# Cross-attention of the samples: four column groups, one for each head, inside the prompt's blocks

### What does this kernel compute?

```python
def cross_attn(h, kv, wq, wo):
    B, T = h.shape[:2]
    q = (h @ wq).reshape(B, T, X_HEADS, X_HD) * (X_HD ** -0.5)
    s = jnp.einsum('bqhd,bmhd->bhqm', q, kv[:, :, 0].astype(q.dtype)).astype(jnp.float32)
    p = jax.nn.softmax(s, axis=-1).astype(q.dtype)
    o = jnp.einsum('bhqm,bmhd->bqhd', p, kv[:, :, 1].astype(q.dtype)).reshape(B, T, X_HEADS * X_HD)
    return o @ wo
```

### What does the change do?

Head h of the samples gets PSUM partitions 32h to 32h + 31, row b of them for sample b, so that scores and values are 256 columns wide on 128 partitions. Four products in a row go to four column groups. Weights stand in own columns of zeroed tiles, which one strided copy fills. Samples' scores, softmax and values are placed between the prompt's blocks, and stay in one scalar unit.

On TensorE:

```diff
-                    for c in range(DC):
-                        ins = mm(keys[0:32, 0:MEM], QXP[:, b * DC + c, :], mk[:, b % 2, c, :], start=(b == 0 and c == 0),
-                                 stop=(b == NB - 1 and c == DC - 1))
...
+                    for c in range(2):
+                        for h in range(NH):
+                            ins = mm(keys[32 * h:32 * h + 32, 0:MEM], QXP[:, b, 2 * h + c, :], mk[:, b % 2, 2 * h + c, :],
+                                     start=(b + c == 0), stop=(b == NB - 1 and c == 1))
+                ins.then_inc(sem(f"slot_free{s}"), 1)
...
+                    for t in range(2):
+                        for h in range(NH):
+                            ins = mm(keys[32 * h:32 * h + 32, 512:512 + MEM], XST[:, b, t, h, :], mv[:, b % 2, t, h * MEM:(h + 1) * MEM],
+                                     start=(b + t == 0), stop=(b == NB - 1 and t == 1))
+                ins.then_inc(sem(f"slot_free{s}"), 1)
...
+            scores(0)
+            scores(1)
+            pe.wait_ge(sem("qxp_ready"), due("qxp_ready"))
+            sample_scores(0)
+            sample_scores(1)
+            turn_probs(0)
+            values(0)
+            scores(2)
+            sample_scores(2)
+            sample_scores(3)
+            turn_probs(1)
+            values(1)
+            scores(3)
             pe.wait_ge(sem("xs_probs"), due("xs_probs"))
-            pe.wait_ge(sem("vector_unit_free"), due("vector_unit_free"))
-            u = take_unit["vector"]()
             for t in range(2):
-                ins = nc.tensor.transpose(u[:, t * 32:(t + 1) * 32], XS[:, t * P:(t + 1) * P], ident[0:32, 0:32])
-            ins.then_inc(sem("vector_unit_ready"), 1)
+                ins = nc.tensor.transpose(keys[:, t * P:(t + 1) * P], XS[:, t * P:(t + 1) * P], ident[:, :])
+            ins.then_inc(sem("samples_turned"), 1)
+            turn_probs(2)
+            values(2)
             pe.wait_ge(sem("xs_T"), due("xs_T"))
...
-                for t in range(2):
-                    for lo in (0, 512):
-                        ins = mm(u[0:32, lo:lo + 512], XST[:, 2 * b + t, :], mv[:, b % 2, t, lo:lo + 512],
-                                 start=(b + t == 0), stop=(b == NB - 1 and t == 1))
...
+            sample_values(0)
+            sample_values(1)
+            turn_probs(3)
+            sample_values(2)
+            sample_values(3)
+            values(3)
             pe.wait_ge(sem("xo_ready"), due("xo_ready"))
...
+            for c in range(2):
+                ins = nc.tensor.transpose(keys[:, c * P:(c + 1) * P], XO[:, c * P:(c + 1) * P], ident[:, :])
+            ins.then_inc(sem("samples_turned"), 1)
```

On DVE (ScalarE follows the same order):

```diff
-            for b in range(NB):
-                for h in range(4):
-                    ins = V.tensor_copy(QXP[:, b * DC + 2 * h:b * DC + 2 * h + 2, 4 * b + h], QX[:, 2 * h:2 * h + 2, S + b])
...
+            V.tensor_copy(own_columns, QX[:, :, S:T].rearrange("p c b -> p b c")).then_inc(sem("qxp_ready"), 1)
...
+            keys = key_units[l]
+            shift_scores(0)
+            shift_scores(1)
+            scale_probs(0)
+            read_values(0)
+            shift_scores(2)
+            scale_probs(1)
+            samples_used(sampled[8 * l + 3])
+            V.tensor_reduce(small[:, 104:105], keys[:, 0:MEM], AX, ALU.max, negate=True).then_inc(sem("sample_shifted"), 1)
...
+            read_values(1)
+            dve.wait_ge(sem("sample_exp"), due("sample_exp"))
+            V.reciprocal(small[:, 105:106], small[:, 105:106]).then_inc(sem("vector_steps"), 1)
...
+            V.tensor_scalar(XS, XS, small[:, 105:106], None, ALU.mult).then_inc(sem("xs_probs"), 1)
...
+            V.memset(XST[:, :, :, :, :], 0.0).then_inc(sem("vector_steps"), 1)
...
+            shift_scores(3)
+            dve.wait_ge(sem("samples_turned"), due("samples_turned"))
+            V.tensor_copy(own_columns, keys[:, 0:MEM].rearrange("p (x r) -> p r x", r=32)[:, 0:NB, :]).then_inc(sem("xs_T"), 1)
...
+            scale_probs(2)
+            read_values(2)
+            scale_probs(3)
+            samples_used(sampled[8 * l + 7])
+            V.tensor_copy(XO, keys[:, 512:512 + MEM]).then_inc(sem("xo_ready"), 1)
...
+            read_values(3)
+            dve.wait_ge(sem("samples_turned"), due("samples_turned"))
...
+            V.tensor_copy(high, got).then_inc(sem("vector_steps"), 1)
...
+            V.tensor_tensor(low.bitcast(F16), got, high, ALU.subtract).then_inc(sem("vector_steps"), 1)
```

More of the change, by code:

```diff
@@ L243, in body @@
     XPT = at(13376, 8, P)
[L244 to L248, removed]
+    QXP = at(14400, NB, DC, 32)
+    XST = at(14400, NB * 2 * NH * 32).rearrange("p (b t h r) -> p b t h r", b=NB, t=2, h=NH)
+    own_columns = at(14400, NB, 257)[:, :, 0:256:32]
+    XS = at(16456, MEM)
+    XO = at(16456, MEM)
     AO = parts_at(16768, DC)
@@ L412, in body @@
     memory = [n for n in direct if stream[n][0] == "mem"]
+    sampled = [n for n in direct if stream[n][0] == "memkv"]
     queues = [1] * len(stream)
@@ L1084, in sample_scores, with sample_values, turn_probs @@
                 for b in (2 * pair, 2 * pair + 1):
-                    for c in range(DC):
-                        ins = mm(keys[0:32, 0:MEM], QXP[:, b * DC + c, :], mk[:, b % 2, c, :], start=(b == 0 and c == 0),
-                                 stop=(b == NB - 1 and c == DC - 1))
[L1088 to L1105, removed]
+                    for c in range(2):
[3 more added lines that the diff above has]
+                ins.then_inc(sem(f"slot_free{s}"), 1)
+            def sample_values(pair):
+                s, filled = next_slot("memkv")
+                pe.wait_ge(sem(f"slot_ready{s}"), filled)
+                mv = slot_view(s, 2, 2, D)
+                for b in (2 * pair, 2 * pair + 1):
+                    for t in range(2):
[3 more added lines that the diff above has]
+                ins.then_inc(sem(f"slot_free{s}"), 1)
+            def turn_probs(qb):
                 pe.wait_ge(sem("xprobs"), due("xprobs"))
@@ L1113, in cross, with values @@
                 ins.then_inc(sem("scalar_unit_ready"), 1)
+            def values(qb):
                 pe.wait_ge(sem("xprobs_T"), due("xprobs_T"))
@@ L1122, in cross @@
                 ins.then_inc(sem("vector_unit_ready"), 1)
+            pe.wait_ge(sem("scalar_unit_free"), due("scalar_unit_free"))
+            keys = take_unit["scalar"]()
+            key_units.append(keys)
+            pe.sem_inc(sem("scalar_unit_ready"), 1)
+            scores(0)
[6 more added lines that the diff above has]
+            scores(2)
@@ L1148, in cross @@
-            pe.wait_ge(sem("xo_ready"), due("xo_ready"))
[L1149 to L1153, removed]
+            sample_values(0)
[3 more added lines that the diff above has]
+            sample_values(3)
@@ L1637, in cross, with read_probs @@
             keys = next_unit()
[L1638 to L1642, removed]
+            due("scalar_unit_ready")
+            def read_probs():
+                act.wait_ge(sem("scalar_unit_ready"), due("scalar_unit_ready"))
                 next_unit()
@@ L1647, in cross @@
                 act.sem_inc(sem("xprobs_T"), 1)
-            due("scalar_unit_ready")
+            exp_scores(0)
+            exp_scores(1)
+            read_probs()
+            exp_scores(2)
+            read_probs()
+            act.wait_ge(sem("sample_shifted"), due("sample_shifted"))
+            A(XS, keys[:, 0:MEM], ACT.Exp, bias=small[:, 104:105], accum_out=small[:, 105:106]).then_inc(sem("sample_exp"), 1)
+            act.wait_ge(sem("sample_exp"), sent("sample_exp"))
+            exp_scores(3)
+            read_probs()
+            read_probs()
             sent("scalar_unit_free")
-            act.wait_ge(sem("xs_max"), due("xs_max"))
-            A(XS, XS, ACT.Exp, bias=small[0:32, 104:105], accum_out=small[0:32, 105:106]).then_inc(sem("xs_exp"), 1)
-            act.wait_ge(sem("xs_exp"), sent("xs_exp"))
             norm(X, H if l == 0 else None, fresh=True)
@@ L2373, in shift_scores, with scale_probs @@
                 dve.wait_ge(sem("xmax"), sent("xmax"))
-            V.memset(QXP[:, :, :], 0.0).then_inc(sem("vector_steps"), 1)
+            V.memset(QXP[:, :, :, :], 0.0).then_inc(sem("vector_steps"), 1)
             dve.wait_ge(sem("vector_steps"), sent("vector_steps"))
             dve.wait_ge(sem("qx_ready"), due("qx_ready"))
-            for b in range(NB):
-                for h in range(4):
-                    ins = V.tensor_copy(QXP[:, b * DC + 2 * h:b * DC + 2 * h + 2, 4 * b + h], QX[:, 2 * h:2 * h + 2, S + b])
[L2381 to L2387, removed]
+            V.tensor_copy(own_columns, QX[:, :, S:T].rearrange("p c b -> p b c")).then_inc(sem("qxp_ready"), 1)
+            dve.wait_ge(sem("qxp_ready"), sent("qxp_ready"))
+            def scale_probs(qb):
                 m = 132 + 8 * (qb % 2)
@@ L2393, in cross, with read_values @@
                 dve.wait_ge(sem("xprobs"), sent("xprobs"))
+            def read_values(qb):
```

(46 more changed lines are left out.)

### What did one profiled run look like?

One profiled execution on the slowest core, in us unless ns is written; L12 is line 12 of the kernel. 1 busy time (PEld: TensorE's weight loads), 2 busy tenths in 40 slices (PEclk: granted clock), 3 DMA queues, 4 the chain that ended last, 5 costly groups with the idle time before them and its releaser, 6 DMA issues. The chain is left out here.

```text
span 2939.4 us, 44366 instructions
## 1 busy us (share of the span) xinstructions
PE 2487.1 (85%) x17817; PEld 1849.1 (63%) x17817; DVE 1873.6 (64%) x2185; ACT 957.7 (33%) x1346; POOL 178.1 (6%) x268
## 2 busy tenths in 40 slices
PE   6957889579898899996989868987599999999992
PEld 5756657258764788885767747746265656666561
DVE  5466687873632645346566765424598989898973
ACT  2102123001120100002221221202487878788860
POOL 1131000220100000000000000000200000000001
PEclk9977889766999999998999989997799999999995
DMA  5555323344534222123232213242699999999963
GB/s 178 132 171 184 118 101 108 91 114 144 201 115 172 87 87 107 60 87 116 90 115 90 90 62 115 92 174 79 230 384 379 392 377 392 376 394 377 392 250 94
DMA packets 156880, 537.68 MB, mean 183 GB/s; under 512 B 15788, under 2 KB 51544, under 8 KB 149058
## 3 DMA queue, kind: packets, MB, share of 16 engines
q1 hardware_dynamic: 122018, 439.46, 39.7%
q0 software_dynamic: 18528, 85.75, 8.6%
q10 hardware_dynamic: 16128, 9.64, 1.2%
HBM read 501.55 MB, written 45.80 MB: 186 GB/s over the span
## 5 line engine op out<-in xcount | busy, mean ns | idle before, releaser
L766 PE MATMUL vector_unit<-arena,weight_parts 128*128 128x260 bf16 (+1 forms) x3888 | 447.4, 278 | 26.2 <-DVEq L2672 11.9
L766 PEld LDWEIGHTS vector_unit<-arena,weight_parts 128*128 128x128 f16 (+1 forms) x3888 | 384.4, 99 | 84.7 <-DVEq L2672 12.6
L1358 PE MATMUL vector_unit<-weight_parts,arena 128*128 128x512 bf16 (+3 forms) x1536 | 318.4, 364 | 3.7 <-PE scalar_unit L1320 3.0
L766 PE MATMUL scalar_unit<-arena,weight_parts 128*128 128x260 bf16 (+3 forms) x2160 | 249.3, 277 | 12.7 <-DVE arena L1940 12.4
L1358 PEld LDWEIGHTS vector_unit<-weight_parts,arena 128*128 128x128 f16 (+1 forms) x1536 | 148.1, 98 | 150.3 <-issue 7.2
L766 PEld LDWEIGHTS scalar_unit<-arena,weight_parts 128*128 128x128 f16 (+2 forms) x2160 | 212.7, 99 | 45.8 <-issue 8.1
L2784 DVE SCALAR_TENSOR_TENSOR weight_parts<-stream_ring,weight_parts 128x2048 f16<-128x2048 f32 (+2 forms) x108 | 204.8, 1942 | 21.6 <-ACT weight_parts L1784 21.3
L2784 DVE SCALAR_TENSOR_TENSOR weight_parts<-arena,weight_parts 128x2048 f16<-128x2048 f32 (+2 forms) x106 | 196.5, 1897 | 26.8 <-ACT weight_parts L1784 26.8
L1174 PE MATMUL scalar_unit<-arena,weight_parts 128*128 128x260 bf16 (+1 forms) x1536 | 177.6, 277 | 9.5 <-ACT arena L1692 7.7
L1874 DVE TENSOR_TENSOR weight_parts<-stream_ring,weight_parts 128x4096 bf16<-128x4096 f32 (+3 forms) x45 | 184.2, 4094 | 1.5
L1784 ACT ACTIVATE weight_parts<-stream_ring 128x2048 bf16<-128x2048 f32 (+2 forms) x108 | 170.4, 1632 | 10.2 <-PE scalar_unit L1358 10.2
(11 more groups left out here) (487 smaller groups left out, 3553.6 us busy)
## 6 DMA issues: line engine op xcount, KB each, us to landing
stream_ring<-in_expert_w_gu SPq DMA_DIRECT2D x80, 1024.0 KB, 9.3
arena<-in_expert_w_gu SPq DMA_DIRECT2D x80, 1024.0 KB, 9.4
arena<-in_expert_w_dn SPq DMA_DIRECT2D x64, 704.0 KB, 8.3
stream_ring<-in_expert_w_dn SPq DMA_DIRECT2D x64, 704.0 KB, 7.6
stream_ring<-in_mem_kv SPq DMA_DIRECT2D x16, 2048.0 KB, 7.6
stream_ring<-in_ffn_w_gu SPq DMA_DIRECT2D x11, 2048.0 KB, 7.7
stream_ring<-in_xattn_wkv SPq DMA_DIRECT2D x8, 2048.0 KB, 7.8
stream_ring<-in_w_in_odd SPq DMA_DIRECT2D x8, 2048.0 KB, 7.7
```

The costliest lines, as they stand in the source:

```text
L766: ins = mm(u[0:cols, a * 512:a * 512 + w], weight if i else weight.bitcast(F16), x.bitcast(F16) if j else x, start=(k == 0 and i + j == 0) ...
L1358: ins = mm(bank, stay if x else stay.bitcast(F16), move.bitcast(F16) if w else move, start=(k == 0 and x + w == 0), stop=(k == kc - 1 and ...
```

### How long did it take before?

| | |
|---|---|
| time, median of 3 runs | 2931.98 us (2930.98 to 2932.07) |
| span of the profiled execution | 2939.4 us |
| PE busy | 2487.1 us (85%) |
| DVE busy | 1873.6 us (64%) |
| ACT busy | 957.7 us (33%) |
| mean granted TensorE clock | 0.909 of full speed |

### Did it help?

Faster: a run takes 2.4% less time than it did.

| | before | after |
|---|---|---|
| time, median of 4 runs each | 2931.48 us (2929.09 to 2932.07) | 2866.40 us (2864.80 to 2868.14) |
| ratio, 95% interval | | 0.9764 (0.9746 to 0.9781) |
| span of the profiled execution | 2939.4 us | 2865.1 us |
| stretch in layer 1, in layer 2 | 108.8, 108.5 us | 74.2, 74.4 us |

The kernel is 65 us faster. The two stretches are 68.6 us shorter, so the gain lies in them.

A forecast was written before the change was run, and what follows sets the result against it. TensorE, busy 92 of 108.8 us, was taken to set the end of the stretch in each layer. 39 + 8 - 10 = 37 us a layer, 74 us for two, gave 2858 us, range 2838 to 2910 us.

The forecast's parts named there:

- The products fall to a third, 39 us saved: Samples' score and value products, each layer: 28.4 + 29.8 us fall to 9.5 + 9.5 us if four column groups overlap.
- The samples' softmax moves into the blocks and the tail shrinks, 8 us saved: Turn of samples' probabilities: idle 4.95 and 2.38 us go; tail behind last product shrinks about 0.7 us; 8 us a layer.
- New waits, 10 us lost: Block 2's turn waits for DVE, about 5 us; last two value pairs wait for load slots, about 5 us more.
- If the groups ran one after another and the multiplies covered the waits, it would be about 2915 us: Samples' products in both layers: column groups run serially, with fewer waits; about 2915 us, no chance of its own given.

### Why the prediction held, and which of its terms missed

The forecast was 2858 us, within 2838 to 2910; measured were 2866.4 us. It took the gain from TensorE's products for the samples, in a stretch of 108.8 us in each layer in which TensorE is busy for 92 and sets the end. The main cause of the outcome is what it hung the sum on: neighbouring multiplies that go to different column groups run at once. In the changed kernel's order, with multiplies of full width and no groups, the time was 0.9964 of the kernel before; with the groups it was 0.9764. Point by point, for the first layer, from the two traces:

- **The products fall to a third, 39 us saved.** Measured 58.2 to 16.6 us, 41.6 us saved, with 1.7 us of the 16.6 due to a low clock. A multiply of 256 columns fell from 443 to 114 ns. I had no row for this and guessed a third; it was nearly a quarter. That the groups overlap at all was a judgement, not read from a row. That tiles run weight loads and multiplies in parallel, as the Trainium skill says on the page "TensorEngine Tiling (Array Packing)", section "Key Properties", agrees with the trace. The Trainium skill, page "TensorE: Matmul & The Clock Gate", section "Measured speedup vs the span model", has 2.38 times for three column groups with 512 columns. Scaled to four groups, an estimate from that figure, it would be 3.2 times; measured here are 3.9 times with fp32 data and 256 columns, and the measurement decides.
- **The samples' softmax moves into the blocks and the tail shrinks, 8 us saved.** The 4.95 and 2.38 us of idle time around the turn (transposition) of the samples' probabilities are gone, and the way from TensorE's last product to the output projection is 3.3 instead of 3.8 us: 7.9 us.
- **New waits, 10 us lost.** Right in kind and place: 6.1 us for DVE ahead of the turn of the probabilities of prompt block 2, where 5 were forecast, and 4.3 + 1.4 us for the loads of the samples' last two value pairs, where 5 were. With three waits of about 0.5 us more, all waits cost 13.2 us, 3 more than forecast. With the zeros of the values' weights written earlier the first wait was 1.9 us shorter. With the values of the last prompt block put ahead of the last two pairs the waits for loads were 3.3 us shorter and the stretch 5.1 us; the rest came from DVE's last reading, which left the tail, and from the clock.
- **What the sum left out: the clock.** This is the term that failed. The forecast let every line keep its duration. But behind the wait of 6.1 us the granted clock stood at 0.53 for 9.7 us, the level of 1.2 GHz for nearly all of them, where it had been 1.00 (2.4 GHz) before the wait. The turn took 1.97 us instead of 1.09 and the values 6.62 instead of 3.84: 3.7 us. One of the last pairs, behind the wait of 4.27 us, took 3.60 us instead of 1.93 at a clock of 0.56: 1.7 us more, 5.3 us in this layer. The trace of the kernel before already held the effect: behind 4.95 us of idle time the turn of the samples' probabilities and the start of their values ran at a low clock, and the first half of these values took 15.82 us, the second 13.99. So 1.8 of the 41.6 us saved in the products are this low clock, too. From 896.8 to 899.6 us, around that turn, the clock was 0.50, and at the start of the values (the number behind POOL):

```profile
899.62:906.60 6.98, 6.98 (x12) 1.65 (x13) 0.00 (x0) 0.00 (x0) 0.00 (x0) 0.72 0.00 0
```

- **The sum.** Forecast 39 + 8 - 10 = 37 us. Measured 41.6 + 7.9 - 13.2 - 3.7, and about 2 us of small waits that went (one of four reads of the turned probabilities now has work in front of it, 1.2 us; two waits of 0.3 and 0.6 us are gone): 34.6 us. The second layer saved 34.0 us. In the median time 65 us of these 68.6 arrived. That 34.6 lies so near 37 is in part luck: the products and the small waits gave 4.6 us more than forecast, and the waits and the clock took 6.9 us more.
- **If the groups ran one after another and the multiplies covered the waits, it would be about 2915 us.** The kernel with full-width multiplies comes near this case: 0.9964 of the kernel before is 2921 us. Its waits for loads are gone, but the 6.1 us for DVE stayed, with 0.57 of the clock for 9.6 us behind it.

The forecast had the new placing gain 8 us a layer and lose 10 by its waits. Alone it is worth little: with the new order and full-width multiplies 8 of the 68.6 us in both stretches were saved. But the groups alone are not worth the rest. With the groups and the order of before, 30 us were saved. There the shorter products uncovered things that they used to cover: DVE's 1.2 us steps (2.25 us of waiting in each block), the loads (6.0 and 1.3 us), and with this idle time the clock (the prompt's values took 24.2 instead of 15.4 us). The samples' softmax behind the last block still cost its wait, 5.8 us. With each score multiply done twice in that kernel it was faster by about 10 us a layer: the added work filled the idle time, the clock stayed at 1.00 in the blocks, and the prompt's values were back at 15.4 us. Two pairs in a row, as the change has them, do with real work what the doubling did with useless work: 3.66 us of products in front of the turn and 0.5 us of waiting.

Once the groups are there, the placing is worth 38.6 us more in the two stretches. Set line by line in the first layer, where it is 18.6 us, about 9 us of it are lines that run at the higher clock again, 6.3 are the waits around the samples' softmax, and 1.7 are shorter waits for loads; the waits for DVE in the prompt's blocks add up to nearly the same in both kernels (9.0 and 7.6 us), in four pieces there and mostly in one here.

The Trainium skill, page "TensorE: Matmul & The Clock Gate", section "Why this matters for your kernels", advises against long pauses between bursts of multiplies if the clock is to stay up. The trace agrees: behind the waits of 6.1 and 4.3 us the clock was 0.53 and 0.56. The kernel with the groups in the order of before does not fit so simply: the waits in its blocks were 2.25 and 1.22 us, with a turn of 1.09 us between them, and the clock fell all the same.

### What carries over to other kernels?

If products use only 32 columns, give neighbours in the instruction stream different column groups: alternating groups took 3.66 us for what took 8.17 us with four in a row to one group and 14.0 us at full width. Then look again at the rest of the stretch, since short products uncover steps of other engines and loads, and idle time on TensorE is paid twice, once as a wait and once as a low clock for the work behind it. In a forecast, ask of each new wait of some us what it would cost if the work behind it ran at half speed for a while; here it was 3.7 us behind a wait of 6.1 and 1.7 behind one of 4.3.

### What did the runs show of the hardware that was not expected?

- Four column groups with fp32 operands and 256 streamed columns ran 3.9 times as fast as one (114 and 443 ns a multiply). With one change of group after every four multiplies it was still 1.7 times.
- The clock fell although no single wait was as long as those of the changed kernel: with 1.93 us of products, 2.25 us idle, a turn of 1.09 us and 1.22 us idle, the next 6.38 us had a granted clock of 0.55. With 3.66 us of products and 0.52 us idle in their place it stayed at 1.00.
- Of two 2 MB loads issued within 1.9 us of each other, the second bears the cost. In the first layer of the kernel after, the first of such two landed after 8.6, 8.8 and 7.5 us and the second after 11.8, 11.9 and 10.7 us; in the kernel before, where loads were issued at least 6.8 us apart, one took 7.4 to 8.9 us. With two under way the core moved up to 433 GB/s, with one up to 437, so they share one rate. The loads of the kernel after, with KB each and the median us to landing, beside 7.6 us for the same loads before:

```profile
stream_ring<-in_mem_kv SPq DMA_DIRECT2D x6, 2048.0 KB, 9.8
```
